# Bias written ahead to three row tiles of the output, ScalarE's scaling and adding stores in the last norm

## The edit

In the stage of the convolution's projections SyncE writes the bias, repeated over 128 rows, to tiles 0 to 2 of the output. In the last stage the second expert rows of tiles 0 and 1 are gathered without adding, into buffers of their own, and VectorE adds them (`sum_rows`); the centring pass is done in two halves, one of them before and one behind the refinement; for tiles 0 to 2 ScalarE scales the rows, and GpSimd issues stores that add them to the output. Tile 3 is scaled and given its bias by VectorE, and stored plainly. The bias's tile is loaded later than before and to another place.

```diff
@@ SyncE
+            def bias_rows(t):
+                sp.dma_start(out[0, t * P:(t + 1) * P, :], ln2_b[0].partition_broadcast(P))\
+                  .then_inc(s_lnp[2], 16)
             for i in range(N_CONV):
+                if i < TT - 1:
+                    bias_rows(i)
                 load(Q_CONV + i, i % RAW, 8, piece_rows(w_in2, 8 * (i % 2), 8, conv_col(i // 2), UC))
...
-            for i in range(TT + 2):
+            for i in range(TT + 1):
                 sp.wait_ge(s_lo, lo_count(blocks, i - RAWM))
...
+                    sp.dma_start(lng2[:], ln2_g[0].partition_broadcast(P)).then_inc(s_lnp[2], 16)
+            sp.wait_ge(s_lo, lo_count(blocks, 10 - RAWM))
+            sp.dma_start(lnb2[:], ln2_b[0].partition_broadcast(P)).then_inc(s_ldt, 16)
-            for t in range(TT - 1):
-                sp.wait_ge(s_rows[t], 3 if t < 2 else 2)
-                sp.dma_start(out[0, t * P:(t + 1) * P, :], xr[:, t, :]).then_inc(s_out, 16)
             for half in range(2):
                 sp.wait_ge(s_rows[TT - 1], 2 + half)
-                sp.dma_start(out[0, T - P:T, halves[half]], xr[:, TT - 1, halves[half]]).then_inc(s_out, 16)
+                sp.dma_start(out[0, T - P:T, halves[half]], xr[:, TT - 1, halves[half]]).then_inc(s_lnp[2], 16)
@@ GpSimd
+            def second_rows(t):
+                pool.indirect_dma_start(
+                    out=yg2[t][:], out_offset=None, in_=yb_d[:, :],
+                    in_offset=bass.IndirectOffsetOnAxis(ap=back[:, t, 1:2], axis=0)).then_inc(s_yr[t], 16)
+            def add_store(t, cols=slice(0, D)):
+                pool.dma_start(out[0, t * P:(t + 1) * P, cols], xr[:, t, cols], accum_op=ALU.add).then_inc(s_out, 16)
             pool.wait_ge(s_ybz, 16 * N_ZERO)
-            for first_tile in (0, 2):
-                for t in (first_tile, first_tile + 1):
-                    pool.wait_ge(s_xr[t], 16)
-                    add_rows(t, 0, s_ya[t])
-                for t in (first_tile, first_tile + 1):
-                    pool.wait_ge(s_ya[t], 16)
-                    add_rows(t, 1, s_yr[t])
+            for t in range(2):
+                pool.wait_ge(s_xr[t], 16)
+                add_rows(t, 0, s_ya[t])
+            for t, slot in enumerate((5, 8)):
+                pool.wait_ge(s_lo, lo_count(blocks, slot - RAWM))
+                lk.link(pool.tensor_tensor(zeros[:, 0:2 * TT], zeros[:, 0:2 * TT], zeros[:, 2 * TT:4 * TT], ALU.add))
+                second_rows(t)
+            for t in range(2, TT):
+                pool.wait_ge(s_xr[t], 16)
+                add_rows(t, 0, s_ya[t])
+            for t in range(2, TT):
+                pool.wait_ge(s_ya[t], 16)
+                add_rows(t, 1, s_yr[t])
+            pool.wait_ge(s_lnp[2], 16 * (TT - 1))
+            for t in range(TT - 1):
+                pool.wait_ge(s_xn, 2 * t + 2)
+                add_store(t)
@@ ScalarE
             for t in range(TT):
                 root(LN1 + t, slice(t, t + 1))
+                if t == TT - 1:
+                    break
+                act.wait_ge(s_rs, LN1 + t + 1)
+                for half in range(2):
+                    act.wait_ge(s_cen, 2 * t + half + 1)
+                    act.activation(xr[:, t, halves[half]], xr[:, t, halves[half]], ACT.Copy,
+                                   scale=rstd[:, t:t + 1]).then_inc(s_xn, 1)
@@ VectorE
+            def sum_rows(t):
+                dve.wait_ge(s_ya[t], 16)
+                dve.wait_ge(s_yr[t], 16)
+                tt(xr[:, t, :], xr[:, t, :], yg2[t][:], ALU.add).then_inc(s_rows[t], 1)
+            sum_rows(0)
             for c in range(4):
...
+            sum_rows(1)
...
-                stt(xr[:, t, :], banks[:].rearrange("p c n -> p (c n)"), mv[:, t, 0:1], lng2[:],
-                    ALU.subtract, ALU.mult).then_inc(s_cen, 1)
+                centre(0)
                 dve.wait_ge(s_sq, LN1 + t + 1)
...
-                link(tt(rstd[:, sl], nmr[:, sl], tmp4[:, sl], ALU.mult))
-                dve.wait_ge(s_cen, t + 1)
-                for cols in (slice(0, D),) if t < TT - 1 else halves:
-                    stt(xr[:, t, cols], xr[:, t, cols], rstd[:, sl], lnb2[:, cols], ALU.mult, ALU.add)\
-                        .then_inc(s_rows[t], 1)
+                tt(rstd[:, sl], nmr[:, sl], tmp4[:, sl], ALU.mult).then_inc(s_rs, 1)
+                centre(1)
...
+            for cols in halves:
+                stt(xr[:, TT - 1, cols], xr[:, TT - 1, cols], rstd[:, TT - 1:TT], lnb2[:, cols], ALU.mult, ALU.add)\
+                    .then_inc(s_rows[TT - 1], 1)
@@ TensorE
                 if t >= 2:
-                    pe.wait_ge(s_cen, t - 1)
-                pe.wait_ge(s_yr[t], 16)
+                    pe.wait_ge(s_cen, 2 * (t - 1))
+                    pe.wait_ge(s_yr[t], 16)
+                else:
+                    pe.wait_ge(s_rows[t], 3)
```

More of the change, by code:

```diff
@@ L242, in build_trunk @@
         lng2 = at("lng2", [P, D], 128)
-        lnb2 = at("lnb2", [P, D], 136)
+        lnb2 = at("lnb2", [P, D], 188)
+        yg2 = [at("yg2_0", [P, D], 136), at("yg2_1", [P, D], 96)]
         ybh = at("ybh", [P, D], 164, F32R)
@@ L322, in build_trunk @@
         s_x = [sem(f"x_loaded{i}") for i in range(TT)]
-        s_lnp = [sem("ln0_loaded"), sem("ln1_loaded"), sem("ln2_loaded")]
+        s_lnp = [sem("ln0_loaded"), sem("ln1_loaded"), sem("ln2_bias_stored_then_gain_loaded_then_last_rows_stored")]
         s_prm = sem("parameters_loaded")
-        s_ldt = sem("log_dt_loaded")
+        s_ldt = sem("log_dt_then_ln2_bias_loaded")
         s_nat = sem("log_dt_spread")
@@ L588, in _ @@
                 else:
-                    sp.dma_start((lng2, lnb2)[i - TT][:], (ln2_g, ln2_b)[i - TT][0].partition_broadcast(P))\
-                      .then_inc(s_lnp[2], 16)
-            for t in range(TT - 1):
-                sp.wait_ge(s_rows[t], 3 if t < 2 else 2)
-                sp.dma_start(out[0, t * P:(t + 1) * P, :], xr[:, t, :]).then_inc(s_out, 16)
+                    sp.dma_start(lng2[:], ln2_g[0].partition_broadcast(P)).then_inc(s_lnp[2], 16)
+            sp.wait_ge(s_lo, lo_count(blocks, 10 - RAWM))
+            sp.dma_start(lnb2[:], ln2_b[0].partition_broadcast(P)).then_inc(s_ldt, 16)
             for half in range(2):
                 sp.wait_ge(s_rows[TT - 1], 2 + half)
-                sp.dma_start(out[0, T - P:T, halves[half]], xr[:, TT - 1, halves[half]]).then_inc(s_out, 16)
-            sp.wait_ge(s_out, 16 * (TT + 1))
+                sp.dma_start(out[0, T - P:T, halves[half]], xr[:, TT - 1, halves[half]]).then_inc(s_lnp[2], 16)
+            sp.wait_ge(s_lnp[2], 16 * (TT + 2))
+            sp.wait_ge(s_out, 16 * (TT - 1))
         @block.gpsimd
@@ L1813, in _, with centre @@
                     .then_inc(s_yq, 1)
-            dve.wait_ge(s_lnp[2], 32)
+            sum_rows(1)
+            dve.wait_ge(s_lnp[2], 16 * TT)
             for t in range(TT):
                 sl, banks = slice(t, t + 1), (dn, ex)[t % 2]
+                def centre(half):
+                    stt(xr[:, t, halves[half]].rearrange("p (c n) -> p c n", c=2), banks[:, 2 * half:2 * half + 2, :],
+                        mv[:, t, 0:1], lng2[:, halves[half]].rearrange("p (c n) -> p c n", c=2),
+                        ALU.subtract, ALU.mult).then_inc(s_cen, 1)
                 dve.wait_ge(s_acc, t + 1)
@@ L1829, in _ @@
                 link(ts(tmp4[:, sl], tmp4[:, sl], -0.5, 1.5, ALU.mult, ALU.add))
-                link(tt(rstd[:, sl], nmr[:, sl], tmp4[:, sl], ALU.mult))
-                dve.wait_ge(s_cen, t + 1)
-                for cols in (slice(0, D),) if t < TT - 1 else halves:
-                    stt(xr[:, t, cols], xr[:, t, cols], rstd[:, sl], lnb2[:, cols], ALU.mult, ALU.add)\
-                        .then_inc(s_rows[t], 1)
+                tt(rstd[:, sl], nmr[:, sl], tmp4[:, sl], ALU.mult).then_inc(s_rs, 1)
+                centre(1)
+            dve.wait_ge(s_ldt, 32)
+            dve.wait_ge(s_rs, LN1 + TT)
+            dve.wait_ge(s_cen, 2 * TT)
+            for cols in halves:
+                stt(xr[:, TT - 1, cols], xr[:, TT - 1, cols], rstd[:, TT - 1:TT], lnb2[:, cols], ALU.mult, ALU.add)\
+                    .then_inc(s_rows[TT - 1], 1)
         @block.tensor
```

## What the kernel has to compute

```python
def layer_norm(x, g, b):
    mu = jnp.mean(x, axis=-1, keepdims=True)
    var = jnp.mean(jnp.square(x - mu), axis=-1, keepdims=True)
    return (x - mu) * lax.rsqrt(var + LN_EPS) * g + b

# yb: the expert rows, sorted by expert and padded to blocks of 128 rows
out = jnp.zeros((T + 1, d)).at[buf_tok].add(yb)[:T]      # two rows for each token
x = layer_norm(ALPHA * x + out, ln2_g, ln2_b)
```

## Baseline

| | before |
|---|---|
| median of 3 runs | 2413.63 us (2409.04 to 2413.93) |
| profiled execution | 2411.14 us, span 2409.5 us |
| granted TensorE clock, mean | 0.992 of full speed |
| busy: TensorE matmul / VectorE / ScalarE / GpSimd | 97% / 68% / 51% / 6% |
| HBM traffic | 590.32 MB read, 57.11 MB written |

### One profiled run, no edit

How to read it: one execution, slowest core, us unless ns; L and a number is a source line. 1 busy time by engine, 2 the same in 40 slices (tenths; PEclk the granted TensorE clock), 3 DMA queues, 4 the chain that set the end, 5 groups by cost and what they waited for, 6 DMA issues and landing times.

```text
span 2409.5 us, 29419 instructions
## 1 busy us (share of the span) xinstructions
PE 2340.9 (97%) x11240; PEld 1935.9 (80%) x11240; DVE 1628.9 (68%) x1424; ACT 1231.4 (51%) x959; POOL 132.8 (6%) x199
## 2 busy tenths in 40 slices
PE   6999999999999999999969999999999999999996
PEld 5888888888888888887857888888888888888883
DVE  7766734813333235465677888888888888888887
ACT  4222223122222232333446778777777787777771
POOL 0000110110000010110011000000000000000011
PEclk9999999999999999999989999999999999999998
DMA  8553753748633445475659999999999999999997
GB/s 263 187 137 105 157 129 108 156 141 274 215 94 99 143 154 173 167 270 195 213 181 347 406 406 408 422 384 383 379 386 386 386 384 402 382 384 384 390 389 196
DMA packets 204076, 648.48 MB, mean 269 GB/s; under 512 B 25292, under 2 KB 115620, under 8 KB 145540
## 3 DMA queue, kind: packets, MB, share of 16 engines
q1 hardware_dynamic: 181156, 562.15, 63.6%
q0 software_dynamic: 13136, 60.15, 9.5%
q10 hardware_dynamic: 9712, 25.19, 2.9%
HBM read 590.32 MB, written 57.11 MB: 269 GB/s over the span
## 4 chain that ended last, share of the span: by engine, by line
PE 92%; DMA 3%; DVE 3%; ACT 1%; issue 1%; SPq 0%; POOL 0%; DVEq 0%; ACTq 0%; POOLq 0%
PE dn L1856 12%; PE dn L1857 12%; PE dn L1858 12%; PE dn L124 11%; PE dn L126 11%; PE dn L125 10%; PE ex L124 5%; PE ex L126 5%; PE ex L125 5%; DMA xr<-yb_d,back 2%; PE ex L1856 1%; PE ex L1858 1%; PE ex L1857 1%; PE dn L2187 1%; DMA raw<-in_w_down 1%; PE ex L1982 1%
## 5 line engine op out<-in xcount | busy, mean ns | idle before, releaser
L1168 DVE TENSOR_TENSOR mlo<-raw,mhi 128x2048 fp32r<-128x2048 f32 x380 | 854.9, 2287 | 106.0 <-ACT mhi L823 105.6
L823 ACT ACTIVATE mhi<-raw 128x2048 fp32r<-128x2048 f32 x384 | 724.2, 1916 | 130.7 <-PE dn L126 87.8
L1163 DVE TENSOR_TENSOR wlo<-raw,whi 128x2048 fp32r<-128x2048 f32 x120 | 275.0, 2292 | 544.2 <-ACT whi L817 544.0
L817 ACT ACTIVATE whi<-raw 128x2048 fp32r<-128x2048 f32 x120 | 229.9, 1916 | 742.0 <-PE dn L1858 606.2
L124 PE MATMUL dn<-mhi,xg_hi 128*128 128x512 f32 x1024 | 401.2, 392 | 5.9 <-DVE xg_lo L1753 4.9
L1856 PE MATMUL dn<-xT_hi,whi 128*128 128x512 f32 x1024 | 401.1, 392 | 0.0
L126 PE MATMUL dn<-mlo,xg_hi 128*128 128x512 f32 x1024 | 399.3, 390 | 0.0
L125 PE MATMUL dn<-mhi,xg_lo 128*128 128x512 f32 x1024 | 399.2, 390 | 0.0
L1858 PE MATMUL dn<-xT_hi,wlo 128*128 128x512 f32 x1024 | 399.0, 390 | 0.0
L1857 PE MATMUL dn<-xT_lo,whi 128*128 128x512 f32 x1024 | 399.0, 390 | 0.0
L124 PEld LDWEIGHTS dn<-mhi,xg_hi 128*128 128x128 f32 x1024 | 192.8, 188 | 46.2 <-DVE xg_lo L1753 5.3
(11 more groups left out here) (403 smaller groups left out, 2385.1 us busy)
## 6 DMA issues: line engine op xcount, KB each, us to landing
raw<-in_w_gate SPq DMA_DIRECT2D x128, 1024.0 KB, 10.1
raw<-in_w_up SPq DMA_DIRECT2D x128, 1024.0 KB, 7.7
raw<-in_w_down SPq DMA_DIRECT2D x128, 1024.0 KB, 9.9
raw<-in_w_in SPq DMA_DIRECT2D x64, 1024.0 KB, 6.1
raw<-in_w_o SPq DMA_DIRECT2D x32, 1024.0 KB, 5.3
yb_d<-zrow SPq DMA_DIRECT2D x16, 1024.0 KB, 9.5
raw<-in_w_glu SPq DMA_DIRECT2D x16, 1024.0 KB, 5.4
sg_d<-sgst ACTq DMA_DIRECT2D x32, 256.0 KB, 2.1
```

The source lines that it names most:

```text
L817: act.activation(whi[:, s % RD, :], raw[:, s, :], ACT.Copy).then_inc(s_hi, 1)
L823: act.activation(mhi[:, i % RM, :], expert_raw(i % RAWM), ACT.Copy).then_inc(s_hi, 1)
L1163: tt(wlo[:, s % RD, :], raw[:, s, :], whi[:, s % RD, :].bitcast(F32), ALU.subtract).then_inc(s_lo, 1)
L1168: tt(mlo[:, i % RM, :], expert_raw(i % RAWM), mhi[:, i % RM, :].bitcast(F32), ALU.subtract)\
```

## Timing with the edit

About level: a run takes 0.22% less time than it did.

The changed kernel takes 2406.89 us (median of 11 runs, 2402.86 to 2412.80) against 2412.63 us for the kernel before (11 runs, 2409.04 to 2414.54). The ratio is 0.9978 with a 95% interval of 0.9970 to 0.9986: about 5.3 us faster. The forecast was 2407.0 us.

The account below looks back on a forecast made before the run. The prediction took the DMA engines to set the pace after the last expert block; freed gathers and shorter VectorE tiles gave about 2403 us against 2409.5 us in the profile, a 6.5 us gain: 2407.0 us, between 2401.5 and 2413.0.

Parts of the forecast that it names:

- The DMA engines bound the tail, and making two adding gathers plain frees about 5.8 us.: After the last expert block: DMA engines set the pace; two gathers made plain free about 5.8 us of DMA time.
- Tile 2's rows near 2376 us.: Last stage: earlier-issued gathers bring tile 2's rows near 2376 us, against its second gather landing at 2381.3 us before.
- The sum: Whole tail: the profile's span ends at about 2403 us against 2409.5 us, a gain of 6.5 us.
- TensorE needs 5 to 7.7 us for tile 2.: Last stage: TensorE takes 5 to 7.7 us for a tile; tile 2 leaves VectorE near 2390 us.
- VectorE's 8.4 us for a tile become 6.1 us.: Last tiles: without the last scaling of 2.35 us, a tile costs VectorE about 6.1 us instead of 8.4 us.
- The two additions of 2.3 us fall into idle time.: VectorE's two new additions, about 2.3 us each, fall into its idle time before 2370.4 us.
- Adding stores: 10.5 us for tile 2's, ending beside the last plain store, about 1 us lost.: At the end: tile 2's adding store starts near 2391 us, ends near 2401.7 us and collides a little with the last store.
- The way to be slower: Tile 2's adding store into HBM needs 19 us, time about 2416 us; slower by over 0.2% had chance 0.09.
- The bias stores cost nothing.: Convolution's projections: bias stores move 3 MB while the DMA engines are half idle, at no cost.

## Afterwards

### Why the forecast held, and where a step of it was off

The main cause of the gain, stated outright: two MB of gathers stopped adding on DMA engines that were full, so the rows of tiles 2 and 3 arrived sooner, and VectorE was quick enough to use that because ScalarE had taken its scaling passes. Neither half is enough. With the gathers changed alone the tail behind the last expert matmul went from 46.9 to 44.7 us (2.1 us), with the norm and the stores changed alone to 45.7 us (1.2 us), with both to 41.6 us (5.3 us). The times agree in order (ratios 0.9988, 0.9993 and 0.9978), though their intervals overlap and the second is not clear of no change. Each tail is of one profile; three further kernels with plain second gathers and the new norm gave 39.4, 41.8 and 43.0 us. All three are below either half alone. Nor is the order of the gathers the main cause: with the plain gathers kept and GpSimd's wait ahead of tile 2's first gather put back, tile 2's rows landed at 16.8 us, against 18.65 us before the change and 15.3 us with it.

- **The DMA engines bound the tail, and making two adding gathers plain frees about 5.8 us.** Right. The estimate took 5.3 us for each adding MB and 2.4 us for each plain one from the queue shares in the last 86 us of the old trace. Tile 3's second rows landed 20.2 us after the last expert matmul instead of 25.95 us. With the two gathers adding again into cleared buffers, and all else as in the change, they were back at 26.0 us, and the ratio went from 0.9978 to 0.9994; a control with the same clearing and plain gathers gave 19.9 us. With the gathers changed alone, the share of the queue that carries them fell from 49.6% to 42.7% of the same 86 us, which is 5.9 us. The DMA page of the Trainium skill, "DMA: Bandwidth & Descriptors" (section "Rules for kernel authors"), says that an accumulating DMA reads its destination and writes it later. This trace can't show the reads by themselves, but the extra cost of adding (20.2 and 26.0 us for tile 3's rows) agrees with that.
- **Tile 2's rows near 2376 us.** This step missed. From the last expert matmul that was 13.4 us; measured 15.3 us, so 3.3 us were gained and not 5.3 us. The sum moved tile 2's landing by nearly the whole of the freed work, but only tile 3's came 5.8 us sooner. Tile 2's first gather was issued 5.7 us sooner (10.0 instead of 4.3 us ahead of the last expert matmul), took 14.9 us instead of 12.2 us, and so landed 2.9 us sooner; the second gather, which waits for it, took 10.1 us instead of 10.5 us. A reading that fits, and that no run tested, is that the gathers of tiles 2 and 3 share the full engines, so that the one that lands last gets the whole saving and the earlier one a part.
- **TensorE needs 5 to 7.7 us for tile 2.** Right as a range. The forecast's own positions, rows at 2376 us and tile 2 leaving VectorE at 2390 us, leave 7.9 us for tile 2 on TensorE; it took 7.3 us, at a lowered clock. So tile 2 left VectorE at 28.8 us after the last expert matmul where the forecast had 27.4 us: 1.9 us for the rows, less 0.5 us on TensorE.
- **VectorE's 8.4 us for a tile become 6.1 us.** Right: 6.13 us. Of the three scaling passes taken away only one counted, 2.3 us, because the others lay ahead of the wait for tile 2.
- **The two additions of 2.3 us fall into idle time.** Right: VectorE began tile 0 at 7.8 us after the last expert matmul in both kernels.
- **Adding stores: 10.5 us for tile 2's, ending beside the last plain store, about 1 us lost.** Tile 2's adding store took 7.9 us, from 2394.47 to 2402.4 us, and had landed before the end; still the stretch from the last pass to the end grew by 0.8 us, and leaving that store out brought it back. The reason given, sharing at the end, fits; the size was right. The way to be slower, a store of 19 us, did not come: the three landed in 7.9 to 10.6 us. Its price was also added up wrong, as 2391 and 19 us are 2410 us and not 2412 us.
- **The bias stores cost nothing.** The six profiles of kernels that have them start the last expert matmul at 2360.0 to 2364.1 us (mean 2362.1 us), the two without them at 2361.4 and 2362.6 us. No cost can be seen in that scatter. From 400 to 800 us, where they run, TensorE is busy for all of the 400 us in both kernels, and the DMA engines' share is 0.54 instead of 0.53.

The sum was 6.5 us; the profiles' tails give 5.3 us and the medians 5.7 us. The term that was mis-sized is tile 2's landing, put 1.9 us too early. That the median of 2406.89 us lies within 0.1 us of the forecast of 2407.0 us is luck: the forecast subtracted a gain that was 0.8 us too large from a median of three runs of the kernel before that was 1.0 us higher than the median of eleven (2413.63 against 2412.63 us). Single runs of the changed kernel spread over 10 us.

### What to carry to other kernels

Where DMA engines are full, price each transfer by what it does: here a gather that adds took 5.3 us of the sixteen engines for each MB and plain traffic 2.4 us, and a vector addition in an idle slot replaced the adding at no cost that can be seen. A wait with two parents, a transfer and an engine, gives its gain only when both come sooner, so test the halves alone before crediting either. Count a tail from a landmark just ahead of it when the stages before scatter by as much as the effect.

### What was not expected of the hardware

TensorE's clock at tile 2 differed between kernels whose idle time ahead of it differed by a few tenths of a us. Two tables of stretches, of the kernel after (the third line lies within the second) and of the one in which GpSimd clears the buffers ahead of plain gathers; the columns are the stretch in us, its length, the busy time of PE, PEld, DVE, ACT and POOL with instructions in brackets, the granted clock, DMA share and GB/s:

```profile
2377.00:2379.50 2.50, 0.08 (x1) 0.00 (x0) 2.50 (x4) 2.25 (x2) 0.00 (x0) 1.00 0.99 193
2379.50:2386.80 7.30, 7.26 (x17) 3.91 (x18) 4.52 (x12) 2.50 (x3) 1.80 (x2) 0.77 1.06 212
2381.00:2382.00 1.00, 1.00 (x2) 0.34 (x1) 1.00 (x1) 0.20 (x1) 0.00 (x0) 0.50 0.95 197
```
```profile
2376.70:2378.90 2.20, 0.02 (x1) 0.03 (x1) 2.20 (x4) 2.15 (x2) 0.00 (x0) 1.00 1.00 205
2378.90:2384.30 5.40, 5.39 (x17) 3.13 (x18) 4.76 (x12) 1.79 (x4) 0.95 (x1) 1.00 1.05 215
```

After 2.46 us without rows the granted clock fell within tile 2 to 0.50, the level of 1.2 GHz, and came back; its mean over the tile was 0.77, and the tile took 7.3 us. After 2.19 us it stayed at 1.00, the level of 2.4 GHz, and the tile took 5.4 us. The other six profiles line up with these two: with the gathers changed alone 2.33 us of idle time left the clock full, with the first eight matmuls in 3.67 us, and after 3.56 to 6.79 us of idle time the eight took 5.37 to 5.91 us. No run changed the idle time alone, so that it is the cause is likely but not shown. The 1.9 us is most of the difference between the tails of 41.6 and 39.4 us. The Trainium skill, "TensorE: Matmul & The Clock Gate" (Part 1), says that "the default state is throttled, and activity releases the throttle"; the trace agrees, as tile 3 ran at full clock again, its first eight matmuls in 3.59 us against tile 2's 5.37 us. Whether filling the wait for tile 2 with other work on TensorE would keep the clock up was not tried.
